# Hybrid attention and mLSTM block with a gated FFN: the last FFN group's gate and up products joined into one 512-wide product

**Profiler page.** How to read it: one execution, slowest core, us unless ns; L and a number is a source line. 1 busy time by engine, 2 the same in 40 slices (tenths; PEclk the granted TensorE clock), 3 DMA queues, 4 the chain that set the end, 5 groups by cost and what they waited for, 6 DMA issues and landing times.

```text
span 391.3 us, 5097 instructions; the slowest of 8 cores (389.1 to 391.3 us)
## 1 busy us (share of the span) xinstructions
PE 385.1 (98%) x2008; PEld 314.7 (80%) x2008; DVE 256.6 (66%) x305; ACT 212.9 (54%) x265; POOL 57.0 (15%) x53
## 2 busy tenths in 40 slices
PE   7999999999999999999999999999999999999997
PEld 6888868888888889888887788987567888888895
DVE  3550032455899314766719977668778999999982
ACT  4657550811122352306267676467649998787760
POOL 1140450020603112294310000100000000000000
PEclk8999999999999999999999999999999999999999
DMA  7999641415110205650335586879999999999941
GB/s 193 309 342 331 214 68 44 178 56 111 55 54 17 74 18 162 216 135 0 93 120 164 196 276 200 320 232 307 337 346 297 320 332 346 336 315 312 342 158 55
DMA packets 29296, 78.10 MB, mean 200 GB/s; under 512 B 8872, under 2 KB 10128, under 8 KB 29272
## 3 DMA queue, kind: packets, MB, share of 16 engines
q1 hardware_dynamic: 22984, 76.31, 59.8%
q10 hardware_dynamic: 5888, 0.90, 2.3%
q0 software_dynamic: 400, 0.55, 0.4%
HBM read 77.14 MB, written 0.55 MB: 199 GB/s over the span
## 4 chain that ended last, share of the span: by engine, by line
PE 91%; DVE 5%; ACT 2%; DMA 1%; issue 1%; SPq 0%; DVEq 0%; ACTq 0%
PE PS L502 7%; PE PS L504 7%; PE PS L503 7%; PE PS L962 5%; PE PS L964 5%; PE PS L963 5%; PE PS L515 4%; PE PS L516 4%; PE PS L586 4%; PE PS L594 4%; PE PS L517 4%; PE PS L587 4%; PE PS L836 4%; PE PS L825 3%; PE PS L827 3%; PE PS L826 3%
## 5 line engine op out<-in xcount | busy, mean ns | idle before, releaser
L483 DVE TENSOR_TENSOR W_lo<-W_raw,W_hi 128x1024 fp32r<-128x1024 f32 x104 | 123.2, 1224 | 37.3 <-ACT W_hi L1039 37.2
L1039 ACT ACTIVATE W_hi<-W_raw 128x1024 fp32r<-128x1024 f32 x113 | 115.7, 1056 | 58.7 <-PE PS L504 17.4
L502 PE MATMUL PS<-W_hi,actT_hi 128*128 128x512 f32 x128 | 49.9, 390 | 0.0
L504 PE MATMUL PS<-W_hi,actT_lo 128*128 128x512 f32 x128 | 49.8, 389 | 0.0
L503 PE MATMUL PS<-W_lo,actT_hi 128*128 128x512 f32 x128 | 49.8, 389 | 0.0
L483 POOL TENSOR_TENSOR W_lo<-W_raw,W_hi 128x1024 fp32r<-128x1024 f32 x9 | 23.7, 2634 | 103.6 <-ACT W_hi L1039 103.5
L962 PE MATMUL PS<-W_hi,h_hi 128*128 128x512 f32 (+1 forms) x96 | 36.6, 382 | 0.0
L964 PE MATMUL PS<-W_hi,h_lo 128*128 128x512 f32 (+1 forms) x96 | 35.7, 372 | 0.0
L963 PE MATMUL PS<-W_lo,h_hi 128*128 128x512 f32 (+1 forms) x96 | 35.7, 371 | 0.0
L504 PEld LDWEIGHTS PS<-W_hi,actT_lo 128*128 128x128 f32 x128 | 24.0, 188 | 5.0
L502 PEld LDWEIGHTS PS<-W_hi,actT_hi 128*128 128x128 f32 x128 | 24.0, 188 | 4.9
(11 more groups left out here) (250 smaller groups left out, 673.5 us busy)
## 6 DMA issues: line engine op xcount, KB each, us to landing
W_raw<-w_slots SPq DMA_DIRECT2D x125, 512.0 KB, 10.3
xT<-x_by_dim SPq DMA_DIRECT2D x6, 512.0 KB, 12.5
X_first<-x SPq DMA_DIRECT2D x5, 512.0 KB, 18.8
X_more<-x SPq DMA_DIRECT2D x3, 512.0 KB, 19.0
xT<-x_by_dim SPq DMA_DIRECT2D x3, 256.0 KB, 6.6
W_raw<-w_slots SPq DMA_DIRECT2D x2, 256.0 KB, 4.9
rstd_bc<-rstd_row ACTq DMA_DIRECT2D x1, 512.0 KB, 4.6
x_own<-x SPq DMA_DIRECT2D x1, 512.0 KB, 8.5
```

The source lines that it names most:

```text
L483: return engine.tensor_tensor(lo, raw(n), hi.bitcast(F32), ALU.subtract)
L502: pe.matmul(PS[:, t, :], actT_hi[:, k, tok], hi[:, cols], start=k == 0, stop=False)
L504: last = pe.matmul(PS[:, t, :], actT_lo[:, k, tok], hi[:, cols], start=False, stop=k == KT - 1)
L1039: act.activation(parts(n)[0], raw(n), ACT.Copy).then_inc(hi_set, 1)
```

**Starting point.**

| what | value |
|---|---|
| time, median of 3 runs | 393.81 us (392.32 to 393.95) |
| time of the profiled execution | 393.13 us |
| its span, slowest core (1) | 391.3 us; all cores 389.1 to 391.3 |
| TensorE (PE) busy | 385.1 us, 98% of the span |
| VectorE (DVE) busy | 256.6 us, 66% |
| ScalarE (ACT) busy | 212.9 us, 54% |
| chain that ended last | PE 91%, DVE 5%, ACT 2%, DMA 1% |
| high part of a slot (L1039, ACT) | 1056 ns on average |
| low part of a slot (L483, DVE) | 1224 ns on average |
| granted TensorE clock of core 1 | 0.996 of full speed |

**Reference program.**

```python
D_FF = -(-8 * D_MODEL // (3 * 256)) * 256      # 2816

def swiglu_ffn(x, g_ffn, w_gate, w_up, w_down):
    h = rms_norm(x, g_ffn)
    return (jax.nn.silu(h @ w_gate) * (h @ w_up)) @ w_down

for l in range(DEPTH):                          # DEPTH = 1
    x = x + hybrid_mixer(...)
    x = x + swiglu_ffn(x, g_ffn[l], w_gate[l], w_up[l], w_down[l])
```

**Patch.** The slots of the last group are ordered gate, up, gate, up instead of gate, gate, up, up. A gate slot and the up slot behind it lie side by side in the ring, and one matmul reads 256 columns of each as its 512 moving columns and writes a whole PSUM bank: gate in the first half, up in the second. The previous group's activations are turned between the two pairs; then two of the four kept down tiles run instead of one, then the last activations are turned, then the other two. On ScalarE and VectorE the copies of the turned activations of the group before come ahead of the split of the last two weight slots, and the tanh comes behind both splits on ScalarE.

```diff
-        if _g == 0:
+        if _g in (0, len(FF_GROUPS) - 1):
             for _half in range(2):
                 for _name in ("gate", "up"):
-                    _unit(f"{_name}0_{_half}", f"w_{_name}", 0, BLOCK, _half * D_MODEL // 2, D_MODEL // 2)
+                    _unit(f"{_name}{_g}_{_half}", f"w_{_name}", _g * BLOCK, FF_GROUPS[_g], _half * D_MODEL // 2,
+                          D_MODEL // 2)
...
+        def both_parts(gate, up):
+
+            at, other = SPLIT_AT[ORDER[gate]], SPLIT_AT[ORDER[up]]
+            assert other == at + 1 and other % RING
+            pair = slice(at % RING, at % RING + 2)
+            return (W_hi0[:, pair, :], W_lo0[:, pair, :]) if at < RING else (W_hi1[:, pair, :], W_lo1[:, pair, :])
+
+        def up_product(g):
+
+            return PS[:, g % 2, FF_GROUPS[g]:BLOCK] if g == len(FF_GROUPS) - 1 else PS[:, 2 + g % 2, 0:FF_GROUPS[g]]
...
+            def hidden_both(g, bank, s):
+
+                width = FF_GROUPS[g]
+                gate, up = hidden_at("gate", g, s), hidden_at("up", g, s)
+                wait_split(pe, gate)
+                wait_split(pe, up)
+                hi, lo = both_parts(gate, up)
+                for i in range(SLOT // width):
+                    k = SLOT // width * s + i
+                    cols = slice(i * width, (i + 1) * width)
+                    dst = PS[:, bank, :].rearrange("p (u n) -> p u n", u=2)
+                    pe.matmul(dst, h2_hi[:, k, :], hi[:, :, cols], start=k == 0, stop=False)
+                    pe.matmul(dst, h2_hi[:, k, :], lo[:, :, cols], start=False, stop=False)
+                    last = pe.matmul(dst, h2_lo[:, k, :], hi[:, :, cols], start=False, stop=k == KT - 1)
+                last.then_inc(slot_used, 2)
...
-            for g in range(1, groups):
+            for g in range(1, groups - 1):
...
-                down(g - 1, range(1 if g == groups - 1 else 4))
+                down(g - 1, range(4))
+            pe.wait_ge(glu_a, groups - 2)
+            hidden_both(groups - 1, (groups - 1) % 2, 0)
+            turn_a(groups - 2)
+            hidden_both(groups - 1, (groups - 1) % 2, 1)
+            down(groups - 2, range(2))
             turn_a(groups - 1)
-            down(groups - 2, range(1, 4))
+            down(groups - 2, range(2, 4))
             down_last(groups - 1)
...
 (ScalarE)
-                while n < min(N_SLOTS, last + 2 * RING):
+                while n < min(N_SLOTS - 2, last + 2 * RING):
                     split_hi(n)
                     n += 1
-                wait_used(act, last)
+                if g == len(FF_GROUPS) - 1:
+                    a_part(g - 1)
+                    split_hi(N_SLOTS - 2)
+                    split_hi(N_SLOTS - 1)
+                    wait_used(act, LAST_SLOT["up", g])
+                else:
+                    wait_used(act, last)
...
 (VectorE)
-                while n < min(N_SLOTS, LAST_SLOT["gate", g] + 2 * RING):
+                while n < min(N_SLOTS - 2, LAST_SLOT["gate", g] + 2 * RING):
...
+                if g == len(FF_GROUPS) - 1:
+                    a_part(g - 1)
+                    lo(N_SLOTS - 2)
                 dve.wait_ge(tanh_ff, g + 1)
...
-            lo(*range(n, N_SLOTS))
+            lo(N_SLOTS - 1)
             a_part(len(FF_GROUPS) - 1)
```

More of the change, by code:

```diff
@@ L117, in hidden_at @@
         return FIRST[f"{name}0_{s // 2}"] + s % 2
+    if g == len(FF_GROUPS) - 1:
+        return FIRST[f"{name}{g}_{s}"]
     return FIRST[f"{name}{g}"] + s
@@ L1319, in _ @@
                                scale=ffn_stat[:, 4:5]).then_inc(tanh_ff, 1)
-                if g:
+                if 0 < g < len(FF_GROUPS) - 1:
                     a_part(g - 1)
-            while n < N_SLOTS:
-                split_hi(n)
-                n += 1
             a_part(len(FF_GROUPS) - 1)
@@ L1753, in _ @@
                                          ALU.add, ALU.mult).then_inc(glu_a, 1)
-                if g > 1:
+                if 1 < g < len(FF_GROUPS) - 1:
                     a_part(g - 1)
-                while n < min(N_SLOTS, LAST_SLOT["up", g] + 2 * RING - (2 if g == 0 else 0)):
+                while n < min(N_SLOTS - 2, LAST_SLOT["up", g] + 2 * RING - (2 if g == 0 else 0)):
                     lo(n)
@@ L1764, in _ @@
                 dve.scalar_tensor_tensor(glu[:, g % 2, 0:width], tanh_g[:, g % 2, 0:width], ffn_stat[:, 5:6],
-                                         PS[:, 2 + g % 2, 0:width], ALU.mult, ALU.mult).then_inc(glu_b, 1)
-            lo(*range(n, N_SLOTS))
+                                         up_product(g), ALU.mult, ALU.mult).then_inc(glu_b, 1)
+            lo(N_SLOTS - 1)
             a_part(len(FF_GROUPS) - 1)
```

**Effect.** New time over old: 0.9969, so close to no change.

| | before | after |
|---|---|---|
| time, median of 22 runs each | 393.02 us | 392.05 us |
| lowest | 392.02 us | 391.03 us |
| time of the profiled execution | 393.13 us | 391.46 us |
| its span, slowest core | 391.3 us | 389.7 us |
| mean of its eight cores' spans | 389.7 us | 389.0 us |

The ratio after to before is 0.9969, 95% interval 0.9954 to 0.9984: 1.2 us less, between 0.6 and 1.8; the medians differ by 1.0 us.

A forecast was written before the change was run, and what follows sets the result against it. TensorE, busy 98% of the span, was taken to bound the stage. The sum was 393.8 - 0.3 = 393.5 us, range 392.2 to 394.5, with 0.05 for faster, 0.90 for the same and 0.05 for slower.

The forecast's parts named there:

- the product term: Last gate and up products on TensorE: 24 wide products (5.44 us) replace 48 narrow ones (5.74 us), saving 0.30 us.
- The feared lower rate: Joint product reading two slots runs slower; at half rate 5.4 us more, about 399 us; any slower end had chance 0.05.
- the slack behind the later tanh: Before the last transposes: activations ready near 381.3, TensorE wants them at about 382.3 after two down tiles, about 1 us.
- the base: Time of the kernel before, from which the saving was subtracted: 393.8 us.
- the rest moves and should stay hidden: Later tanh, moved copies and ScalarE's splits finish before TensorE needs them, adding nothing to the path.

The follow-up runs named there:

- the second comparison: The changed kernel timed again with no edit, beside the kernel before: 391.70 us against 392.36 us, ratio 0.9990 (0.9969 to 1.0011).

**Why the prediction missed, and where it was right.**

**What the change does, with its number.** The main cause of the gain, and the only one in every execution, is the joint product, about 0.32 us: 24 products 512 wide at 0.227 us instead of 48 products 256 wide at 0.120 us. The stage from the previous group's first down product to the last VectorE addition takes 20.10 us instead of 20.42. With narrow products put back and all else left as changed it takes 20.42 us again, and the mean of the eight cores' spans is 389.56 us over 12 runs, where the kernel before has 389.53 and the changed kernel 389.13. In all four profiled executions of the changed kernel the stretch from the first FFN transposes to the end takes 79.22 to 79.26 us, mean of eight cores. With the products narrow it takes 79.47 to 79.61 us, with the slots and copies in the old order and in the new, but for one execution with late weights.

**Right: the size of the product term.** The prediction gave it 0.30 us, from the distance between starts; 0.32 was measured. The feared lower rate of a product that reads from two slots did not come: the joint products start every 0.227 us like all others 512 wide.

The Trainium skill, in "TensorE: Matmul & The Clock Gate", section Back-to-back issue gap, gives the isolated distance at full clock as N / 2.4 + 2.5 ns. That would make the fixed part 2.5 ns, and 24 products less would be worth 0.06 us, an estimate from that page. The same section says that in a stream of weight loads and products both set the distance. The traces here have 226.7 ns at 512 columns (5.44 us for 24) and 119.6 at 256 (2.87 us for 24), which makes a fixed part of 12.5 ns (twice 119.6 less 226.7) and five times that gain; the measurement decides.

**Right: the slack behind the later tanh.** The prediction had the activations ready about 1 us ahead of the last transposes. In the changed kernel they are made at 379.92 us and the transposes start at 381.01. With one down tile in between instead of two, TensorE waited on every core and the stage took 20.5 us, so the second tile is needed and not spare.

**Wrong: the base.** The time was put at 393.8 minus 0.3, from the median of three runs. With 22 runs the same kernel has a median of 393.02 us, and that is 0.8 us of the 1.45 us between the 393.5 forecast and the 392.05 measured. By that base the sum is 392.7 us, and the range of 392.2 to 394.5 would have been centred lower; the measured 392.05 lies 0.15 us under its edge. So the first term of the sum failed, and not the saving in the product. The three runs spread over 1.6 us, and the eight cores of one execution over 2.2 us, which said how loosely the base was held. The other 0.65 us is that the medians differ by 0.97 us where 0.3 was forecast. Of this the change's own worth, 0.3 to 0.4 us, is as forecast; the rest is open, and is taken up below.

**Incomplete: "the rest moves and should stay hidden", worth nothing.** The prediction looked only at whether the moved copies of the turned activations would be late in the changed kernel. It did not ask how close they were to being late before, where they stood behind a weight split that waits for a DMA. TensorE waits for the copy when VectorE starts it only 0.73 us ahead of the down product. In the profiled execution of the kernel before, the eight cores had 0.73 to 1.92 us, and one of them did wait, 0.3 us. Over four profiled executions with the old order 10 of 32 cores waited, by 0.17 to 1.31 us. In the worst one, with 40 warming matmuls ahead of the first product instead of 9, all eight did, and the stretch from the first FFN transposes to the end took 80.09 us instead of 79.56 on average. In the changed kernel the distance is 1.24 to 1.93 us and none of 32 cores waited. So the move can have a worth of its own, where the last weight slots land late. With the normal start, which the prediction was for, it had none that the runs show: narrow products in the new order have a mean span within 0.03 us of the kernel before.

**What stays open.** The first comparison measured 1.2 us (0.6 to 1.8), a second one 0.4 us (from 1.2 less to 0.4 more). With TensorE started late, behind 40 warming matmuls, the changed kernel was 0.63 us and, in a second job, 1.0 us below. Of this about 0.32 us is in every execution. By the mean of the eight cores' spans over all runs the change gives 0.40 us in the second comparison and 0.48 and 0.63 us with the late start; the runs of the kernel before in the first comparison have no such mean on record. In the pair with 0.63 us the slowest core of the kernel before had waited 0.17 us for the copy. In the pair with 1.0 us its cores had waited 0.5 us on average in the profiled execution, which had the longest mean span of its five runs, so that the typical worth of the moved copies there is less: 0.25 us by the mean spans, hardly clear of the scatter. With the normal start the wait struck one core of 16, and not the slowest, so it does not explain the rest of the first comparison's 1.2 us. Chance and the chip are the likely cause, which is argued and not shown: the kernel before has medians between 391.91 and 393.48 us in five sets of runs, and two sets in one job differed by 0.45 us. That the change does anything ahead of its stage is not supported: with the late start the first FFN transposes stand at 315.76 and 315.78 us in the changed kernel and at 315.83 and 315.78 us in the one before.

**What to carry to other kernels.**

For a change of a few tenths of a microsecond on eight cores, compare the distance from a mark ahead of the change to the end, as a mean over the cores: here it repeats within 0.04 us for the changed kernel, where the time of the slowest core scatters by over 2 us. The mean of the cores' spans over all runs needs no trace and did nearly as well: two sets of runs of one program agreed within 0.1 us. Before calling a moved copy free, read on all cores how much room it had in its old place and which DMA stands in front of it: where the room differs by 1.2 us between cores of one execution, it can be gone on some core of another. And take the base of a forecast with the spread of its runs, not from the middle one of three.

**What the runs showed of the hardware.**

In the profiled execution of the kernel before, the slowest core was set early. Where TensorE idled 1.7 us for its first inputs, the granted clock stood at 0.50 of full speed (1.2 GHz) from 8 to 10 us and at 0.71 from 10 to 12, and the core reached one and the same later transpose 2.5 us behind another core at 46 us (46.53 against 44.04) as at 310 us (311.91 against 309.39). The wait alone does not decide the clock: another core of that execution idled 1.7 us as well, some 3 us later, kept 1.00 throughout and was 1.1 us behind (310.53).

A product whose 512 moving columns are two runs of 256 in two neighbouring slots costs what one over 512 columns of a single slot costs: both start 0.227 us apart.

With 40 warming matmuls in place of 9 no core waits for inputs, but in the kernel before the first FFN transposes still start between 315.03 and 316.54 us, 1.5 us apart. The stretches show when the warming matmuls speed up, on cores 5 and 0 of that execution (length, TensorE busy with count, weight loads, granted clock, DMA share, GB/s):

```profile
5.00:6.00 1.00, 1.00 (x7) 1.00 (x7) 1.00 0.65 140
6.00:7.00 1.00, 1.00 (x6) 1.00 (x6) 1.00 0.80 115
7.00:8.00 1.00, 1.00 (x10) 1.00 (x9) 1.00 0.88 150
```

```profile
4.00:5.00 1.00, 1.00 (x7) 1.00 (x6) 1.00 0.72 159
5.00:6.00 1.00, 1.00 (x11) 1.00 (x10) 1.00 0.87 209
```

From 6 or 7 a microsecond they go to 10 or 11, two microseconds later on core 5 than on core 0, though the granted clock reads 1.00 throughout. The profile counts 80 steps for the 40 warming matmuls. They take 12.1 us on core 5 and 11.0 us on core 0, and that 1.1 us is the difference between these two cores at the first FFN transposes. Why they speed up when they do, no run here shows.
